# Tokens and the first weight chunk loaded in rows of 4096 bytes

**Trace summary.** The page is one execution under the profiler, slowest core; times in us unless marked ns, Lnnn a source line. Parts: engine busy times, 40 slices in busy tenths (PEclk is TensorE's granted clock), DMA queues, the critical chain, the costliest instruction groups (busy, mean ns, idle before and its releaser), DMA issues. The chain is left out here.

```text
span 248.5 us, 3444 instructions; the slowest of 8 cores (247.6 to 248.5 us)
## 1 busy us (share of the span) xinstructions
PE 239.4 (96%) x1320; PEld 190.6 (77%) x1320; DVE 212.9 (86%) x202; ACT 185.5 (75%) x201; POOL 7.5 (3%) x22
## 2 busy tenths in 40 slices
PE   7999999899999999999999999999999999999990
PEld 6888778577777778778888777888888887888880
DVE  2589498766999999999999979999979869879883
ACT  4669577668999999677767666997576686678923
POOL 0000310420000000000000000000000000000000
PEclk9999999999999999999999999999999999999997
DMA  6999999999999999999999999999999999999402
GB/s 134 311 310 326 336 319 343 346 317 336 322 323 346 310 353 328 355 315 351 326 346 338 347 327 336 340 346 324 326 340 346 339 343 343 338 338 335 158 1 84
DMA packets 12975, 77.02 MB, mean 310 GB/s; under 512 B 1568, under 2 KB 1824, under 8 KB 4256
## 3 DMA queue, kind: packets, MB, share of 16 engines
q1 hardware_dynamic: 12672, 76.48, 92.2%
q10 hardware_dynamic: 288, 0.34, 0.4%
HBM read 76.28 MB, written 0.52 MB: 309 GB/s over the span
## 5 line engine op out<-in xcount | busy, mean ns | idle before, releaser
L983 DVE TENSOR_TENSOR w_lo<-w_raw,w_hi 128x2048 fp32r<-128x2048 f32 (+2 forms) x74 | 157.0, 2148 | 15.9 <-ACT w_hi L718 12.5
L718 ACT ACTIVATE w_hi<-w_raw 128x2048 fp32r<-128x2048 f32 (+1 forms) x72 | 130.6, 1849 | 26.7 <-DMA w_raw<-in_w_stream 23.1
L373 PE MATMUL proj_ps<-w_hi,a_hi 128*128 128x512 f32 x160 | 45.1, 403 | 0.5 <-DVE u L1072 0.5
L373 PE MATMUL proj_ps<-w_lo,a_hi 128*128 128x512 f32 x160 | 43.2, 392 | 0.0
L373 PE MATMUL proj_ps<-w_hi,a_lo 128*128 128x512 f32 x160 | 43.1, 391 | 0.0
L373 PEld LDWEIGHTS proj_ps<-w_lo,a_hi 128*128 128x128 f32 x160 | 29.8, 188 | 7.3 <-DVE w_lo L983 1.0
L373 PEld LDWEIGHTS proj_ps<-w_hi,a_lo 128*128 128x128 f32 x160 | 30.0, 188 | 6.7 <-DVE a_lo L995 0.2
L373 PEld LDWEIGHTS proj_ps<-w_hi,a_hi 128*128 128x128 f32 x160 | 28.5, 188 | 7.7 <-issue 1.5
L393 PE MATMUL sum_ps<-w_hi,b_hi 128*128 128x512 f32 x44 | 17.3, 393 | 0.1
L393 PE MATMUL sum_ps<-w_hi,b_lo 128*128 128x512 f32 x44 | 17.2, 390 | 0.0
L393 PE MATMUL sum_ps<-w_lo,b_hi 128*128 128x512 f32 x44 | 12.3, 390 | 0.0
(11 more groups left out here) (166 smaller groups left out, 272.2 us busy)
## 6 DMA issues: line engine op xcount, KB each, us to landing
w_raw<-in_w_stream SPq DMA_DIRECT2D x68, 1024.0 KB, 21.9
w_raw<-in_w_stream SPq DMA_DIRECT2D x12, 256.0 KB, 8.1
h_f<-in_xt_own SPq DMA_DIRECT2D x2, 256.0 KB, 4.4
hp_f<-in_xt_prev SPq DMA_DIRECT2D x2, 256.0 KB, 8.2
u_t<-in_g_final SPq DMA_DIRECT2D x1, 512.0 KB, 21.6
out_tokens<-x SPq DMA_DIRECT2D x1, 256.0 KB, 2.2
out_tokens<-x ACTq DMA_DIRECT2D x1, 256.0 KB, 2.7
masks<-in_masks SPq DMA_DIRECT2D x1, 128.0 KB, 31.4
```

The source lines that it names most:

```text
L373: last = nc.tensor.matmul(out, st[:, k, :], weights[meets_low][:, cols(k)], start=(k == 0 and j == 0), stop=(k == KT - 1 and j == len(pass ...
L718: nc.scalar.activation(w_hi[i % HI_SLOTS][:, part], w_raw[i % RAW_SLOTS][:, part], ACT.Copy).then_inc(w_hi_ready, step)
L983: V.tensor_tensor(lo, raw, hi.bitcast(F32), ALU.subtract).then_inc(w_lo_ready, end - first)
```

**Old kernel.**

| | before |
|---|---|
| median of 3 timed runs | 268.61 us |
| lowest and highest of them | 248.38 and 268.65 us |
| the profiled execution's own time | 250.27 us |
| its span in the trace | 248.5 us |
| TensorE matmul busy | 239.4 us (96%) |
| VectorE busy | 212.9 us (86%) |
| ScalarE busy | 185.5 us (75%) |
| moved by DMA | 77.02 MB, mean 310 GB/s |
| granted TensorE clock over the span, the eight cores | 0.992 to 0.997 |

**Reference program.**

```python
h = rms_norm(x, g_mix[l])
proj = jnp.einsum('bsd,dn->bsn', h, w_in[l])
cb, cc, cx, q, k, v, gate_c, gate_a = jnp.split(proj, SPLIT_POINTS, axis=-1)
...
k = partial_rotary(k.reshape(b, s, N_KV_HEADS, HEAD_DIM), cos, sin)
v = v.reshape(b, s, N_KV_HEADS, HEAD_DIM)
attn = sliding_window_sink_attention(q, k, v, attn_sinks[l])
```

**Patch.** Each set of tokens is loaded by one transfer with rows of 4096 bytes instead of two with rows of 2048 bytes, and has one semaphore in place of two. The kv chunk is loaded by four transfers of two tiles each instead of eight of one. The transfers for the own tokens, the kv chunk and the previous tokens are six in place of twelve, in the order: own tokens, kv tiles 0 to 3, previous tokens, kv tiles 4 to 7. The host lays the data out to match. What ScalarE, VectorE and TensorE compute, and in which order, is the same.

```diff
-LOADS = [EIGHTHS] + [2] * (CHUNKS - 2) + [4]
+LOADS = [4] + [2] * (CHUNKS - 2) + [4]
...
-        xt_loaded, xt_prev_loaded = ([sem(f"{n}_loaded{half}") for half in range(2)] for n in ("xt", "xt_prev"))
+        xt_loaded, xt_prev_loaded = sem("xt_loaded"), sem("xt_prev_loaded")
...
-            load_turned(h_f, xt_own_d, 0, xt_loaded)
-            load_weights(0, (0,))
-            load_turned(h_f, xt_own_d, 1, xt_loaded)
-            load_weights(0, range(1, 4))
-            load_turned(hp_f, xt_prev_d, 0, xt_prev_loaded)
-            load_weights(0, range(4, 8))
-            load_turned(hp_f, xt_prev_d, 1, xt_prev_loaded)
+            def load_turned(dst, src, loaded):
+                sp.dma_start(dst[:], src.rearrange("p (k t) -> p k t", t=P)).then_inc(loaded, 16)
+
+            load_turned(h_f, xt_own_d, xt_loaded)
+            load_weights(0, range(0, 2))
+            load_turned(hp_f, xt_prev_d, xt_prev_loaded)
+            load_weights(0, range(2, 4))
             load_weights(1)
...
             def turn_tokens(half):
-                pe.wait_ge(xt_loaded[half], 16)
+                pe.wait_ge(xt_loaded, 16)
...
             def split_x(half):
-                act.wait_ge(xt_loaded[half], 16)
+                act.wait_ge(xt_loaded, 16)
...
-                act.wait_ge(xt_prev_loaded[half], 16)
+                act.wait_ge(xt_prev_loaded, 16)
...
-                act.wait_ge(*part_loaded(0, k))
+                act.wait_ge(*part_loaded(0, k // 2))
...
-                dve.wait_ge(loaded[half], 16)
+                dve.wait_ge(loaded, 16)
```

More of the change, by code:

```diff
@@ L283, in load_weights @@
                     sp.dma_start(w_raw[slot][:, part], here).then_inc(part_loaded(i, j)[0], 16)
-            def load_turned(dst, src, half, loaded):
-                sp.dma_start(tiles(dst, half), src[half].rearrange("p (k t) -> p k t", t=P)
-                             ).then_inc(loaded[half], 16)
-            load_turned(h_f, xt_own_d, 0, xt_loaded)
-            load_weights(0, (0,))
-            load_turned(h_f, xt_own_d, 1, xt_loaded)
-            load_weights(0, range(1, 4))
-            load_turned(hp_f, xt_prev_d, 0, xt_prev_loaded)
-            load_weights(0, range(4, 8))
-            load_turned(hp_f, xt_prev_d, 1, xt_prev_loaded)
+            def load_turned(dst, src, loaded):
[4 more added lines that the diff above has]
+            load_weights(0, range(2, 4))
             load_weights(1)
@@ L1400 @@
              "sinks": rows(arr(attn_sinks)[0][order])}
-    features_first = lambda t: np.ascontiguousarray(t.reshape(P, 2, KT // 2, P).transpose(1, 3, 2, 0).reshape(2, P, N))
+    features_first = lambda t: np.ascontiguousarray(t.reshape(P, KT, P).transpose(2, 1, 0).reshape(P, D))
     in_maps = []
```

**Effect.** The kernel now needs 1.3% more time.

| | before | after |
|---|---|---|
| ratio to before, with its 95% interval | | 1.0126 (1.0095 to 1.0158) |
| timed, lowest of 7 | 248.38 us | 251.04 us |
| median of 7 | 268.5 us | 252.34 us |
| the profiled execution's own time | 250.27 us | 252.26 us |
| its span, slowest core | 248.5 us | 250.5 us |

The kernel became slower by 1.26%, about 3.1 us. The ratio, and not the medians, compares the two: five of the seven executions before and two of the seven after took near 270 us, the two after with a granted clock near 0.88 on a pair of cores, and the comparison leaves such executions out.

What follows compares the result with a forecast made beforehand. TensorE was taken to bound the kernel from the first real matmul on; 0.9 us of later start minus 1.2 or 0.7 us of waits gave minus 0.3 to plus 0.2 us, so 248.8 us, range 247.5 to 250.4 us.

Steps and rivals of the forecast that it cites:

- The late tokens: First transposes, now needing all tokens: another 262,144 bytes at 250 GB/s, 1.05 us more; fillers end about 0.9 us later.
- The waits got back: TensorE's two waits in the first 60 us, 0.7 us (weight transfer) and 0.5 us (VectorE), vanish: 1.2 us, or 0.7.
- behind 60 us nothing changes: Kernel after its first 60 us, including the end: no change in time.
- two bases for its time: The time meant: an execution like the profiled one, 250.27 us, or the lowest timed one, 248.38 us.
- The stream 1 to 2 us earlier by longer rows: Weight stream at the start: six fewer issues and half the rows land 3.1 MB 1 to 2 us earlier.
- The way named to the other side: Start: tokens much later than reckoned, first kv rows behind them, waits stay; start slips 2 to 3 us, time 251.5 us.

**Why the prediction was wrong.**

The prediction was 248.8 us, no change that can be seen; the kernel became 1.26% slower. The main cause: the first four transposes stand behind the seventh of 24 filler matmuls in TensorE's fixed order, and now wait for all of the core's own tokens, where the first half was enough. TensorE stood idle there for up to 2.9 us, ran the next fillers slowly, and started the first product of kv at 14.96 us on the slowest core, against 10.32 us. The kernel before with this wait alone added, and no transfer changed, ran at 1.0120 of the time before; the own tokens in one transfer, and nothing else, at 1.0113; the changed kernel with the own tokens back in two halves at 1.0006.

- **The late tokens were sized at 1.05 us, the start of kv at 0.9 us late. This is the step that failed.** The added 262,144 bytes were divided by the mean rate of 5 to 10 us, 250 GB/s. On the slowest core the tokens were read at 7.48 us, against 4.00 us for their first half on the slowest core before, and the first product of kv (keys and values) started 4.64 us late; over the eight cores the tokens were read at 4.60 to 7.48 us, against 3.67 to 4.70 us for the first half before. The trace of before held a warning: there the second half was read at 7.24 us, with one kv tile loaded ahead of it. The bytes alone did not cost so much: with the own tokens back in two transfers, one issued right behind the other, and the rest of the change kept, the second half was there 0.9 us after the first on average, near the forecast. As one transfer with rows of 4096 bytes the same bytes were there another 1.0 us later on average, and 1.8 us later on the core where they came last (7.46 against 5.70 us). A mean rate doesn't say when the last piece of a transfer is there. In the trace each transfer raises its semaphore sixteen times, in parts that end separately; on core 0 after, fifteen of the sixteen for the own tokens came between 4.97 and 5.91 us and the last at 7.46 us, while on core 2 all sixteen came between 4.18 and 4.57 us. The Trainium skill, "DMA: Bandwidth & Descriptors", "Why a DMA increments its semaphore by 16 and not by 1", states that a transfer runs on up to 16 DMA engines that finish independently and that only the full 16 means that all data has landed. The sixteen increments of this trace do end apart, by 2.5 us on core 0. What held the last part back, and why one transfer comes later than two, stays open.
- **Missing in the sum: the fillers behind the idle time.** Ten equal fillers took 2.55 us on one core of the changed kernel and 4.62 us on another; on the slowest core it is, from the first transposes to the second, 5.13 us in place of 3.63 us. In the kernel before they took 2.55 to 3.59 us, and with the added wait alone 2.54 to 4.61 us. The forecast moved the row of fillers as a block. The profile's granted clock reads 1.00, the level of 2.4 GHz, in all of these windows, so the pace is seen only in the matmuls themselves: 0.255 against 0.46 us each on average, and from start to start about 230 ns where they run fast and 427 ns where they run slowly. The Trainium skill, "TensorE: Matmul & The Clock Gate", Part 1, states 215.7 ns from start to start for 512 columns at 2.4 GHz and 426.7 ns at 1.2 GHz, and that the number of slow matmuls at a kernel's start differs from run to run. The slow pace here agrees with it, the fast one is somewhat slower than it states, and here the number differs between the cores of one execution too.
- **Missing too: the time is that of the slowest of eight cores.** The forecast was worked out for one core. The cores on which the tokens came early, at 4.60 and 5.57 us, ended at 246.3 us, where a core of the kernel before usually ends (median 246.2 us in 22 executions); two others ended at 250.4 and 250.5 us.
- **The waits got back, 0.7 to 1.2 us: right in kind, not in size.** Behind the first product of kv the slowest core took 235.5 us in place of 238.2 us. About 1.9 us of these 2.6 us were won in the first 60 us: the same matmul, 400 behind the first kv product, started 46.1 us after it in place of 48.0 us. Some of the remainder is a stop near 205 us that only the traced execution of before has, so "behind 60 us nothing changes" did not hold for this pair of traces, though nothing ties that to the change. A late start alone is enough to lose the waits: with the added wait alone, and the transfers of before, the same stretch took 235.6 to 236.2 us. The forecast also gave two bases for its time, 250.27 and 248.38 us, which lie further apart than its whole sum.
- **The stream 1 to 2 us earlier by longer rows: not seen.** The rate in 5 to 10 us rose to 278 GB/s, and the previous tokens did land earlier, at 10.3 to 12.0 us in place of 14.5 to 16.0 us. But the last part of kv landed at 13.7 to 15.9 us, against 13.6 to 14.9 us before, and with the long rows for kv and the previous tokens alone the time was 1.0006 (0.9985 to 1.0028) of before.
- **The way named to the other side** was tokens that land much later than reckoned, a start 2 to 3 us late and waits that stay, with 251.5 us. The late tokens happened. The start slipped by 4.64 us and the waits went, so the nearness of 251.5 us to the measured 252 us is in part two errors that cancel.

**What to carry to other kernels.**

When transfers are merged, look up what is first in line for the first piece, in the order of the engine that bounds the kernel, and price the wait there by the landing of the last piece on the slowest core, not by bytes over a mean rate: one transfer of 512 KB was there up to 1.8 us later than two of 256 KB issued one behind the other. If the merging is wanted, move the consumer back in that engine's order: the same transfers with the transposes behind ten more fillers cost 0.28% in place of 1.26%. And ask what an engine that idles does at its next work: here an idle time of up to 2.9 us was followed by ten fillers that took up to 4.6 us, where without it they took 2.55 to 3.59 us. Last, check whether the execution that was traced is a usual one before its waits are counted as something to win.

**What was not expected of the hardware.**

A small transfer on another queue lands with the large one that runs beside it. The first table of constants (72 KB, from ScalarE's queue, in rows of 576 bytes) is the same in all kernels. From the view of DMA issues, with the median time from issue to landing, of core 0 before:

```profile
first_table<-in_first_table ACTq DMA_DIRECT2D x1, 72.0 KB, 3.4
```

and of core 0 after:

```profile
h_f<-in_xt_own SPq DMA_DIRECT2D x1, 512.0 KB, 6.7
first_table<-in_first_table ACTq DMA_DIRECT2D x1, 72.0 KB, 6.9
```

It took 3.1 to 4.1 us over the cores before, and 4.0 to 6.9 us after, 0.1 to 0.2 us behind the tokens on every core; with only the own tokens whole it took 4.1 to 5.9 us. That is why the trace names the table as what ended TensorE's idle time in the changed kernel. A cause in keeping with this: the Trainium skill, "DMA: Bandwidth & Descriptors", "Queues, rings and completion order", states that each DMA engine takes turns between the queues that it has work for, and drains a whole packet of typically about 9 to 17 descriptors from one before it turns to the next. The tokens have 128 rows, 8 for each of 16 engines, so by that (an estimate, at one descriptor for a row) the table's part can wait on an engine for all of the tokens' part. This is argued, and no run tests it by itself.

How long TensorE idles doesn't alone tell the pace behind: with the own tokens alone in one transfer one core was idle for 1.8 us and ran its ten fillers in 2.55 us, another was idle for 0.7 us and took 4.50 us.
